# Attention in a decoder layer: normalised probabilities, and values as the stationary operand

**Profiler page.** One profiled execution on the slowest core, in us unless ns is written; L12 is line 12 of the kernel. 1 busy time (PEld: TensorE's weight loads), 2 busy tenths in 40 slices (PEclk: granted clock), 3 DMA queues, 4 the chain that ended last, 5 costly groups with the idle time before them and its releaser, 6 DMA issues.

```text
span 2411.8 us, 33413 instructions; the slowest of 8 cores (2406.8 to 2411.8 us)
## 1 busy us (share of the span) xinstructions
PE 2341.4 (97%) x13297; PEld 1213.4 (50%) x13297; DVE 734.8 (30%) x1287; ACT 424.5 (18%) x964; POOL 142.1 (6%) x267
## 2 busy tenths in 40 slices
PE   6999999999999999989999799999999999999997
PEld 3664466546654566456655344444444444444443
DVE  0112211121112111578687455712111211120128
ACT  0000000000000000073666416000000000000024
POOL 2100000000000000000000000100000000000000
PEclk9999999999999999999999899999999999999999
DMA  9983444334443444316543664754444354435423
GB/s 147 209 164 59 74 69 70 59 66 77 70 70 60 72 70 71 66 53 142 97 85 65 132 138 75 116 96 73 84 70 80 66 91 70 70 73 94 77 77 122
DMA packets 56599, 212.25 MB, mean 88 GB/s; under 512 B 5888, under 2 KB 17280, under 8 KB 48384
## 3 DMA queue, kind: packets, MB, share of 16 engines
q0 software_dynamic: 42480, 165.21, 41.6%
q1 hardware_dynamic: 13968, 44.92, 5.8%
HBM read 360.55 MB, written 14.75 MB: 156 GB/s over the span
## 4 chain that ended last, share of the span: by engine, by line
PE 88%; DVE 4%; DMA 3%; issue 2%; ACT 1%; POOL 0%; DVEq 0%; SPq 0%; ACTq 0%; POOLq 0%
PE ps L214 58%; PE ps L280 25%; PE ps L471 3%; DMA area<-hall_d 1%; DMA xb<-xin 1%; DMA wring<-wst 1%; ACT xb L561 1%; DVE xb L747 1%; DVE area L877 1%; PE ps L409 1%; DVE r L778 0%; DVE area L891 0%; PE ps L340 0%; PE ps L327 0%; DVE bst L726 0%
## 5 line engine op out<-in xcount | busy, mean ns | idle before, releaser
L214 PE MATMUL ps<-xb,wring 128*128 128x384 bf16 (+3 forms) x8240 | 1487.5, 343 | 1.4 <-DMA wring<-wst 1.1
L214 PEld LDWEIGHTS ps<-xb,wring 128*128 128x128 bf16 x8240 | 805.3, 98 | 667.0 <-issue 9.1
L280 PE MATMUL ps<-area 128*128 128x512 bf16 x2904 | 630.2, 379 | 0.0
L786 DVE TENSOR_TENSOR area<-area,ps 128x384 bf16<-128x384 f32 (+1 forms) x220 | 133.6, 607 | 1142.7 <-PE ps L214 1138.7
L280 PEld LDWEIGHTS ps<-area 128*128 128x128 bf16 x2904 | 283.9, 98 | 340.8
L572 ACT ACTIVATE area<-ps 128x384 f32<-128x384 f32 (+1 forms) x220 | 117.4, 534 | 1649.1 <-PE ps L214 1635.2
L778 DVE SCALAR_TENSOR_TENSOR r<-ps,r 128x512 f32<-128x512 f32 x272 | 186.9, 690 | 370.9 <-PE ps L280 363.0
L1065 POOL DMA_DIRECT2D wring<-wst x218 | 115.6, 532 | 1616.2 <-PE ps L214 1396.8
L471 PE MATMUL ps<-wring,area 128*128 128x512 bf16 x512 | 112.5, 379 | 2.3 <-DMA wring<-wst 1.2
L471 PEld LDWEIGHTS ps<-wring,area 128*128 128x128 bf16 x512 | 49.4, 98 | 63.6 <-issue 5.7
L593 ACT ACTIVATE area<-area 128x256 bf16<-128x256 f32 x128 | 63.3, 500 | 16.9 <-DVE area L883 16.4
(11 more groups left out here) (111 smaller groups left out, 575.3 us busy)
## 6 DMA issues: line engine op xcount, KB each, us to landing
wring<-wst POOLq DMA_DIRECT2D x218, 512.0 KB, 6.1
area<-wdn POOLq DMA_DIRECT2D x31, 1408.0 KB, 11.0
r<-xrow SPq DMA_DIRECT2D x9, 1024.0 KB, 37.5
y<-r SPq DMA_DIRECT2D x7, 1024.0 KB, 3.9
area<-vec SPq DMA_DIRECT2D x5, 1024.0 KB, 9.5
xb<-xin POOLq DMA_DIRECT2D x12, 384.0 KB, 24.4
r<-hall_d SPq DMA_DIRECT2D x16, 263.0 KB, 4.8
parked<-r SPq DMA_DIRECT2D x4, 1024.0 KB, 4.2
```

The lines of the kernel that those rows point to most:

```text
L214: mm = e.matmul(out, m.wring[:, w % NW, k, :], src(k), start=(k == 0), stop=(k == KC - 1))
L280: mm = e.matmul(m.ps[bank][:, :], m.hT[:, c, i * 128:(i + 1) * 128], m.dslot[slot][:, c, :], start=(c == 0), stop=(c == FB - 1))
L786: e.tensor_tensor(m.hT[:, c, t0:t0 + n], m.sil[:, i % 2, 0:n], m.ps[pair_bank(f, i) + 1][:, 0:n], ALU.mult).then_inc(m.sem("dve_h%d" % f), 1)
```

**Starting point.**

| | before |
|---|---|
| time, median of 3 runs (lowest) | 2415.64 us (2413.36) |
| profiled execution: its time, span of the slowest core | 2412.81 us, 2411.8 us |
| TensorE (PE) busy, whole span | 2341.4 us, 97% |
| VectorE (DVE) busy, whole span | 734.8 us, 30% |
| ScalarE (ACT) busy, whole span | 424.5 us, 18% |
| matmuls of the back-transposes (L366) and of the product with the values (L353) | 64 and 256 |

**Reference program.**

```python
scores = jnp.einsum('bnqhgd,bnkhd->bnhgqk', qb, kb) * ATTN_SCALE      # blocks of 128 queries x 256 keys
scores = jnp.where(valid, scores, jnp.finfo(jnp.float32).min)
probs = jax.nn.softmax(jnp.concatenate([scores, sink], axis=-1), axis=-1)[..., :-1]
out = jnp.einsum('bnhgqk,bnkhd->bnqhgd', probs.astype(v.dtype), vb)
mixed = jnp.concatenate([attn_out, conv_out], axis=-1) @ w_out + b_out
```

**Modification.** The exponentials are divided by their sums on VectorE before they are transposed (in place, 128 queries x 4 heads x 256 keys in bf16), so the transposes of a step now wait for VectorE (`dve_pn`) instead of ScalarE (`act_e`). In the second product the values are the stationary operand (128 keys x 64 features) and the transposed probabilities of two heads move (256 columns); the two key and value heads write to two halves of the partitions of one bank. The output comes as features by tokens, so the back-transposes (`pe_attn_tail`) and their copies go, and ScalarE copies each step's output to its place. On VectorE the division is now the first work of a turn, where the division of the output was its last.

```diff
 pe_attn:
     t = it + 1
-        e.wait_ge(m.sem("act_e"), t + 1)
+        e.wait_ge(m.sem("dve_pn"), 3 * (t + 1))
...
         for p in range(4):
             for blk in range(2):
-                mm = e.transpose(m.psb[1][:, (p * 2 + blk) * 128:(p * 2 + blk + 1) * 128],
+                at = p // 2 * 4 + blk * 2 + p % 2
+                mm = e.transpose(m.psb[1][:, at * 128:(at + 1) * 128],
                                  m.e_buf[:, t % 2, p, blk * 128:(blk + 1) * 128], m.idb[:, 0:128])
...
     t = it
...
-            e.wait_ge(m.sem("dve_ao"), t)
-        if t >= 2:
-            e.wait_ge(m.sem("act_ao"), t // 2)
-        for p in range(4):
-            for blk in range(2):
-                mm = e.matmul(m.ps[PO][:, p * 64:(p + 1) * 64], m.pT[:, t % 2, p * 2 + blk, :],
-                              m.vv[:, i - 1 + blk, (p // 2) * 64:(p // 2 + 1) * 64],
-                              start=(blk == 0), stop=(blk == 1))
+            e.wait_ge(m.sem("act_ao"), t)
+        for blk in range(2):
+            for x in range(2):
+                at = x * 4 + blk * 2
+                mm = e.matmul(m.ps[PO][x * 64:(x + 1) * 64, 0:256], m.vv[:, i - 1 + blk, x * 64:(x + 1) * 64],
+                              m.pT[:, t % 2, at:at + 2, :], start=(blk == 0), stop=(blk == 1))
         mm.then_inc(m.sem("pe_po"), 1)
-def pe_attn_tail(e, m, it):
-    t = it - 1
-    if 0 <= t < NB and t % 2 == 1:
-        e.wait_ge(m.sem("dve_ao"), t + 1)
-        for c in range(2):
-            for blk in range(2):
-                mm = e.transpose(m.psb[0][:, 512 + (c * 2 + blk) * 128:512 + (c * 2 + blk + 1) * 128],
-                                 m.ao[:, (t // 2) % 2, blk, c * 128:(c + 1) * 128], m.idb[:, 0:128])
-        mm.then_inc(m.sem("pe_ao"), 1)
 act_attn, behind the copy of pT (act_attn_tail goes):
-        e.activation(m.qT[:, 2 * b:2 * b + 2, (i - 1) * 128:(i + 1) * 128],
-                     m.psb[0][:, 512:1024].rearrange("p (c t) -> p c t", c=2), AF.Copy).then_inc(m.sem("act_ao"), 1)
+    t = it
+    if 0 <= t < NB:
+        b, i = t // 8, t % 8
+        e.wait_ge(m.sem("pe_po"), t + 1)
+        e.activation(m.qT[:, 2 * b:2 * b + 2, i * 128:(i + 1) * 128],
+                     m.ps[PO][:, 0:256].rearrange("p (c t) -> p c t", c=2), AF.Copy).then_inc(m.sem("act_ao"), 1)
 dve_attn, now first in it:
+    t = it + 1
+        e.wait_ge(m.sem("act_e"), t + 1)
+        e.tensor_tensor(sv[:, 16:20], sv[:, 16:20], sv[:, 8:12], ALU.add).then_inc(pn, 1)
+        e.wait_ge(pn, 3 * t + 1)
+        e.reciprocal(sv[:, 16:20], sv[:, 16:20]).then_inc(pn, 1)
+        e.wait_ge(pn, 3 * t + 2)
+        e.tensor_tensor(m.e_buf[:, t % 2], m.e_buf[:, t % 2], sv[:, 16:20].unsqueeze(2).to_broadcast([128, 4, 256]),
+                        ALU.mult).then_inc(pn, 1)
 dve_attn, gone from its end (its add and reciprocal as above, then):
-        e.tensor_tensor(
-            m.ao[:, (t // 2) % 2, t % 2, :].rearrange("p (a two d) -> p two a d", two=2, d=64),
-            m.ps[PO][:, 0:256].rearrange("p (two a d) -> p two a d", two=2, a=2),
-            sv[:, 16:20].rearrange("p (two a) -> p two a", two=2).unsqueeze(3).to_broadcast([128, 2, 2, 64]),
-            ALU.mult).then_inc(m.sem("dve_ao"), 1)
```

More of the change, by code:

```diff
@@ L389, in pe_in @@
     pe_unit(e, m, wa, m.ps[2 * (n % 2)][:, 0:size], lambda k: m.xb[:, k, t0:t0 + size], m.sem("pe_ca"))
-    pe_attn_tail(e, m, it)
     if gi == 0:
@@ L411, in pe_conv @@
         mm.then_inc(m.sem("pe_cv"), 1)
-        if p == p0:
-            pe_attn_tail(e, m, it)
 def pe_program(e, m):
@@ L472, in half @@
         return mm
-    e.wait_ge(m.sem("act_ao"), NB // 2)
+    e.wait_ge(m.sem("act_ao"), NB)
     e.wait_ge(m.sem("dve_s1c"), 12)
@@ L601, in act_attn @@
         e.activation(m.pT[:, t % 2].rearrange("p a b -> p (a b)"), m.psb[1][:, :], AF.Copy).then_inc(m.sem("act_pT"), 1)
-def act_attn_tail(e, m, it):
-    t = it - 1
-    if 0 <= t < NB and t % 2 == 1:
+    t = it
+    if 0 <= t < NB:
         b, i = t // 8, t % 8
-        e.wait_ge(m.sem("pe_ao"), t // 2 + 1)
-        e.activation(m.qT[:, 2 * b:2 * b + 2, (i - 1) * 128:(i + 1) * 128],
-                     m.psb[0][:, 512:1024].rearrange("p (c t) -> p c t", c=2), AF.Copy).then_inc(m.sem("act_ao"), 1)
+        e.wait_ge(m.sem("pe_po"), t + 1)
+        e.activation(m.qT[:, 2 * b:2 * b + 2, i * 128:(i + 1) * 128],
+                     m.ps[PO][:, 0:256].rearrange("p (c t) -> p c t", c=2), AF.Copy).then_inc(m.sem("act_ao"), 1)
 def act_conv(e, m, p0):
@@ L663, in act_program @@
         if j >= 18 and j % 2 == 1:
-            act_attn_tail(e, m, it)
             act_attn(e, m, it)
@@ L868, in dve_attn @@
 def dve_attn(e, m, it):
+    t = it + 1
+    if 0 <= t < NB:
+        sv = m.stt[:, t % 4, :]
+        pn = m.sem("dve_pn")
+        e.wait_ge(m.sem("act_e"), t + 1)
[5 more added lines that the diff above has]
+                        ALU.mult).then_inc(pn, 1)
     t = it + 2
@@ L875, in dve_attn @@
         if t >= 4:
-            e.wait_ge(m.sem("dve_ao"), t - 3)
+            e.wait_ge(m.sem("dve_pn"), 3 * (t - 3))
         e.tensor_reduce(sv[:, 0:4], m.s_buf[:, t % 2], AX.X, ALU.max).then_inc(sm, 1)
@@ L1288, in build_program @@
         m.e_buf = carve(60160, [2, 4 * 256], BF16).rearrange("p a (h k) -> p a h k", h=4)
-        m.ao = carve(64256, [2, 2, 256], BF16)
         m.S2c = carve(68352, [TOWN], F32)
```

**Forecast.** TensorE was taken to bound the stretch between the projections, with VectorE becoming the second limit. Of a likeliest 14 us saved on TensorE, half was counted as kept: 7 us off, giving 2408 us, range 2397 to 2421.

**Outcome.** Slower: a run takes 0.53% more time than it did.

The changed kernel takes 2426.8 us (median), the kernel before 2414.14 us in the same comparison: a ratio of 1.0053, 95% interval 1.004 to 1.0066. The change costs 12.7 us. (Times are medians of all executions; the ratios leave out those in which one die ran at a lower clock and took several per cent longer.) The profiled execution of after has a span of 2425.8 us, 14.0 us above that of before.

What follows compares the result with a forecast made beforehand.

Steps and rivals of the forecast that it cites:

- VectorE would get 0.8 us a turn more: Division in VectorE's attention turns: the multiply grows from 128x256 to 128x1024, 0.8 us more in each of 32 steps, 25 us.
- VectorE's share of a window: VectorE between the projections: about five steps per window, so 24.5 becomes about 28.5 of 30 us.
- TensorE would save 6 to 17 us, likeliest 14: TensorE in the attention: back-transposes go (6.2 us), up to 4.7 us of waits go, the product saves 6 us.
- The two column halves would overlap as the convolution's quarters do: Product with the values: alternating column halves overlap, so 128 matmuls take 6 to 7 us instead of 12.7.
- Steps that carry sums of the convolution would make TensorE wait, and half of the gain would stay: Attention steps with convolution sums: VectorE becomes the second limit, TensorE waits, and 7 of 14 us are kept.
- The way to the other side: Slower case: VectorE's steps no longer fit, TensorE waits about 0.6 us per step beyond its saving, about 2430 us; slower 0.02.

**Why the prediction was wrong.**

A gain of 7 us (2408 us, within 2397 to 2421) was forecast; the change costs 12.7 us (2426.8 against 2414.14). The main cause of the slowdown is VectorE's load: it was close to being the limit of the interleaved attention already, the division there grew from 425 to 1226 ns in each of 32 turns, and TensorE's work got no shorter to pay for it. That much load alone, 797 ns a turn that nobody waits for, added to the kernel before, makes it 9.2 us slower; with the multiply cut from 1226 to 226 ns, which leaves most keys undivided, the changed kernel takes 2408.8 us instead of 2426.8. Of the 9.2 us some 1.5 us come from a granted clock of 0.94 in one window of the attention on half of the cores; on the others the attention, from its first to its last score matmuls, is longer by 7.6 us, where the change makes it 11.4 us longer.

- *VectorE would get 0.8 us a turn more.* Right: 1226 against 425 ns. The estimate came from a reduction over as many elements (1212 ns). Between 64 and 1024 elements (226 and 1226 ns) the multiply takes 1.04 ns an element. The Trainium skill, "VectorE: DVE Perf Modes", section "What auto-detection actually checks", asks that every tensor be of 16 bits with a step of one for the mode in which a two-source operation gives two results a cycle; here the broadcast operand is float32 and repeats one element. The 1.04 ns an element are no faster than what two reductions show (628 and 1024 elements in 797 and 1212 ns, 1.05 ns an element), which agrees as far as it goes: no run here has all operands of 16 bits. VectorE's share of a window, forecast at 28.5 of 30 us, came to 26: a turn with sums of the convolution is full at 7.25 us, short gaps included, so a window holds fewer turns than the five that were counted.
- *TensorE would save 6 to 17 us, likeliest 14.* This is the step that failed. It took the busy time of small groups for their cost, by the rule that busy time divided by the count is what one matmul costs: 6.2 us of back-transposes, 12.7 us of the product, 6 of them to be saved. For such small groups the rule fails: busy time counts the end of each group, which runs under the next group's beginning. By starts, the old product took 0.23 us a turn and the back-transposes 0.11 us, together 0.34 us; the new product takes 0.34 us and lengthens the transposes ahead of it from 0.46 to 0.55 us. TensorE's undisturbed turn went from 6.00 to 6.09 us. With the multiply cut to 226 ns the new form gained only 4.4 us over before, and before had spent 4.7 us waiting at the back-transposes.
- *The two column halves would overlap as the convolution's quarters do.* They do overlap, but it brought nothing: the product, put at 6 to 7 us, is 13.1 us by its busy time and 10.9 us by starts (0.34 us in 32 turns), where the old one is 12.7 and 7.4 us. Two of the four matmuls of a turn start together and the other two 0.13 us later, as two short stretches of the timeline of after show:

```profile
1261.55 0.30 PE L353 MATMUL ps<-area 128*64 128x256 bf16 x2
...
1261.68 0.28 PE L353 MATMUL ps<-area 128*64 128x256 bf16 x2
1261.89 0.32 PE L214 MATMUL ps<-xb,wring 128*128 128x352 bf16 x1
```

  From the second pair to the next work there are 0.21 us. The convolution has 64 matmuls in a row to spread such an end over; the product has four. That this is why the overlap brought nothing is a reading of the timeline, and no run tests it. The Trainium skill, "TensorEngine Tiling (Array Packing)", section "Key Properties", says that a change of the tiling mode drains the engine. The longer distances on both sides of the group agree with it: 0.55 instead of 0.46 us from the start of the transposes to the product, 0.34 instead of 0.23 us from the product to the next work. So does the kernel before, in which the old whole-array product took 0.23 us up to whole-array work, but 0.32 us (1260.07 to 1260.39) up to the convolution with its column quarters. No run changes the tiling of one group and nothing else.
- *Steps that carry sums of the convolution would make TensorE wait, and half of the gain would stay.* The mechanism was right, its size was not. This is the second term that failed: the load was put at 7 us, half of the 14, and it cost 18 us (2426.8 us against 2408.8 with the multiply cut), while TensorE gave back only 4.4. The way to the other side that the prediction named, 0.6 us of waits a turn beyond what was saved, is what happened, with about 0.4 us in the mean (12.7 us over 32 turns); on record they are 13 waits of up to 2.3 us, 14.6 us in all.

Between the load alone (9.2 us) and the change (12.7 us) there are 3.5 us, which the 95% intervals of the two times do not separate; on cores at full clock it is 7.6 against 11.4 us from the first to the last score matmuls. Some 2.0 us of this lie in two turns among the query projections, where VectorE has time to spare: the division, first in VectorE's turn, waits for the exponentials, these wait for a maximum that stands behind the division, and the transposes wait for the division. These two turns took 5.22 and 5.46 us before, 5.23 and 5.45 us with the load alone, and 6.30 and 6.38 us in the changed kernel. The remaining 1.8 us stay open: TensorE's longer turn and the transposes, which now wait for VectorE instead of ScalarE, are both in it, and no run tells them apart. That the division's place ahead of the maximum is the main cause was tested by moving it behind: the division's waits for the exponentials went, the transposes waited longer, and the kernel took 2433.2 us.

**What to carry to other kernels.**

Price a small group of matmuls by the distance from its first start to the start of what follows; its busy time holds an end that costs nothing while the next group begins under it. Where two engines take turns, add up the fuller turns of the second engine, gaps included, before work is moved onto it: here an engine at 24 of 30 us in the fuller windows was given 25.5 us more over 32 turns, and the kernel took 9.2 us longer, 7.6 us of them without any loss of clock. Work that stands first in such an engine's turn, and that another engine's result must reach, can cost time even where the engine is not full (2.0 us here). If the work must move there, its form counts first: the same division as four multiplies by one scalar per partition took 9.0 us off the changed kernel, yet stayed 0.2% slower than the kernel before, which divides the smaller output.

**What the runs showed of the hardware.**

Pairs of matmuls on two column halves do start together, but four of them among whole-array matmuls take as long (0.34 us from their start to the next work) as eight whole-array matmuls of 64 columns with half a group of back-transposes (0.23 and 0.11 us), and the transposes ahead of them take 0.55 instead of 0.46 us.

In the kernel with the division behind the maximum, waits of up to 2.8 us ahead of the transposes went with a granted clock of 0.90 to 0.98 in three 30 us windows of the slowest core, so part of those windows ran at 1.2 GHz. The longest wait alone does not tell where this happens: in the changed kernel, with waits of up to 2.3 us, the clock was 1.00 in every such window from 1120 to 1330 us on six cores, but 0.94 in one window on the other two, whose longest wait was 2.3 us as well; with the load added to the kernel before, four cores stayed at 1.00 and four had one window of 0.94, with a longest wait of 2.9 us on either kind.
